# Feed-forward ways up in groups of four channel chunks by 26 products for 32

### Which function is being tuned?

```python
def swiglu(x, w1, w3, w2):
    return (jax.nn.silu(x @ w1) * (x @ w3)) @ w2

h = layer_norm(DN_ALPHA * h + 0.5 * swiglu(h, ffn_w1[i, 0], ffn_w3[i, 0], ffn_w2[i, 0]), ln_g[i, 0], ln_b[i, 0])
# ... the mixing of the layer ...
h = layer_norm(DN_ALPHA * h + 0.5 * swiglu(h, ffn_w1[i, 1], ffn_w3[i, 1], ffn_w2[i, 1]), ln_g[i, 2], ln_b[i, 2])
h = h + (p[i] @ ple_w_proj[i]) * jax.nn.sigmoid(h @ ple_w_gate[i])
```

### What was edited?

A way up of feed-forwards 1, 2 and 3 now makes its first channel pair by plain products of 512 columns (`lead`, four products over eight depth chunks), and the other ten pairs in five groups. A group takes four channel chunks, four depth steps and two token halves, and makes 26 block products where plain ones would be 32; a block product is four matmuls of 256 columns (`w1` and `w3`, each over two depth halves). VectorE makes 28 sums of weight blocks per group, kept three products ahead, and 18 sums of the inputs once per way up. Partial results stay in PSUM banks and are carried on there; ScalarE copies seven of them into another bank (`fork`) and seven into SBUF (`WIDE_HELD`), and VectorE adds fourteen times onto those. A held tile is free for the next group when its gating (`made_at`) is done. The mixed inputs of the way down are made after the last group, not pair by pair.

```diff
+WIDE_FFN, WIDE_GROUPS = (1, 2, 3), 5
+N_PARTS, N_SUMS, N_INPUTS, N_FORKS, N_COPIES, N_ADDED, AHEAD, N_TAIL = 26, 28, 18, 7, 7, 14, 3, 6
...
+    def wide_product(pe, i, u, p, weights, x, x_at, name, fresh):
+        out = opened(pe, g, ("wide", i, u, p))
+        for d in range(2):
+            pe.wait_ge(*x_at(name, d))
+        for half in range(2):
+            for d in range(2):
+                at = (2 * half + d) * P
+                mm = pe.e.matmul(out[:, half * H:(half + 1) * H], weights[:, at:at + P], x(name, d), start=fresh and half == 0 and d == 0,
+                                 stop=half == 1 and d == 1, skip_group_check=True)
+        end(g, mm, ("wide", i, u, p))
+
+    def wide_fork(ac, label, source, scale):
+        for s, value in g.emptied[label]:
+            ac.wait_ge(s, value)
+        ac.e.activation(bank(label), bank(source), ACT.Copy, scale=scale).then_inc(wide_forked, 1)
...
+    def plan_wide(i, u):
+        at = wide_at(i, u)
+        first = wide_block(i, u, 0)
+        g.hold(("wide", i, u, 0), copied_wide(at, 0), bank=0)
+        g.end(("wide", i, u, 0))
...
+        g.hold(("wide", i, u, 2), forked_at(at, 0), bank=0)
...
+        g.hold(("fork", i, u, 4), forked_at(at, 0), bank=2)
+        g.hold(("wide", i, u, 4), copied_wide(at, 2), bank=2)
...
+        g.end(("wide", i, u, 21), blocks=(first + 0, first + 1,))
...
+        g.end(("wide", i, u, 24), blocks=(first + 2,))
...
+        g.end(("wide", i, u, 25), blocks=(first + 3,))
...
+    def tensor_wide(pe, i, u, x, x_at):
...
+        wide_loaded(pe, i, u, 1)
+        wide_product(pe, i, u, 0, raw(3, 1), x, x_at, ("raw", 1, 0), True)
+        pe.wait_ge(*summed_at(at, 0))
+        wide_product(pe, i, u, 1, sums[0], x, x_at, ("sum", 0), True)
+        pe.wait_ge(*summed_at(at, 2))
+        wide_product(pe, i, u, 2, sums[2], x, x_at, ("sum", 2), False)
...
+    def vector_wide_sums(ve, i, u, p):
...
+        if p == 1:
+            wide_loaded(ve, i, u, 0)
+            wide_loaded(ve, i, u, 3)
+            wide_slot_free(ve, before, 1)
+            tt(sums[0], raw(0, 0), raw(0, 1), ALU.add).then_inc(wide_summed, 1)
+        elif p == 2:
+            wide_loaded(ve, i, u, 2)
+            tt(sums[1], raw(1, 0), raw(1, 1), ALU.add).then_inc(wide_summed, 1)
+            wide_loaded(ve, i, u, 1)
+            ve.wait_ge(*summed_at(at, 1))
+            wide_slot_free(ve, before, 10)
+            tt(sums[2], raw(3, 1), sums[1], ALU.add).then_inc(wide_summed, 1)
...
+    def scalar_wide(ac, i, u, p):
+        at, before = wide_at(i, u), wide_before(i, u)
+        if p == 1:
+            ac.wait_ge(*g.done(("wide", i, u, 0)))
+            wide_held_free(ac, before, 7)
+            ac.e.activation(WIDE_HELD[0], bank(("wide", i, u, 0)), ACT.Copy).then_inc(first_copied, 1)
...
+    def vector_wide_out(ve, i, u, p):
...
+        elif p == 26:
+            ve.wait_ge(*g.done(("wide", i, u, 25)))
+            ve.wait_ge(*added_at(at, 1))
+            tt(WIDE_HELD[0], WIDE_HELD[0], bank(("wide", i, u, 25)), ALU.add).then_inc(parts_read, 1)
+            ve.wait_ge(*silu_at(at, 4))
+            wide_make(ve, wide_hidden(u, 1, 1), WIDE_HELD[3][:, 0:H], WIDE_HELD[3], 0.5)
...
+        elif p == 28:
+            ve.wait_ge(*silu_at(at, 7))
+            wide_make(ve, wide_hidden(u, 3, 0), WIDE_HELD[0][:, 0:H], WIDE_HELD[0], 0.5)
...
+    def tensor_wide_ffn(pe, stream, i, h, r, ready):
...
+        for b in FORK_BANKS:
+            out = opened(pe, g, ("cleared", i, b))
+            end(g, pe.e.matmul(out, C("ident"), C("steps"), start=True, stop=True), ("cleared", i, b))
+        lead(pe, stream, g, [("lead", i, q) for q in range(4)], plan[f"ffn{i}_lead"], [h[:, k, :] for k in X_ORDER[i]],
+             lambda n: ready(X_ORDER[i][n]))
+        for u in range(WIDE_GROUPS):
+            tensor_wide(pe, i, u, x, x_at)
...
+    def vector_wide_up(ve, i, h, r, ready):
+        vector_wide_inputs(ve, i, h, r, ready)
+        for p in range(AHEAD):
+            vector_wide_sums(ve, i, 0, p)
+        for u in range(WIDE_GROUPS):
+            for p in range(N_PARTS):
+                if u and p < N_TAIL:
+                    vector_wide_out(ve, i, u - 1, N_PARTS + p)
+                vector_wide_out(ve, i, u, p)
+                if p + AHEAD < N_PARTS:
+                    vector_wide_sums(ve, i, u, p + AHEAD)
+                elif u + 1 < WIDE_GROUPS:
+                    vector_wide_sums(ve, i, u + 1, p + AHEAD - N_PARTS)
...
+    def vector_wide_down(ve, i, r):
...
+        ve.wait_ge(*g.done(("wide", i, WIDE_GROUPS - 1, N_PARTS - 1)))
+        vector_hidden_inputs(ve, i, range(GROUP))
+        vector_mix(ve, unit_of[down_key(i, 0), 0].index)
+        vector_hidden_inputs(ve, i, range(GROUP, 2 * GROUP))
...
-        following = unit_of[key, 0].index + 1
+        following = unit_of[key, 0].index + 1 if c < THIN - 1 else len(units)
```

More of the change, by code:

```diff
@@ L101, in square, with lead_pieces, wide_chunks, wide_pieces @@
     return products
+def lead_pieces(layer, i):
+    order = STRAIGHT if (layer, i) == (1, 0) else IN_PAIRS
+    return [[(name, (layer, i), whole(k), whole(m)) for k in order] for m in (1, 0) for name in ("ffn_w1", "ffn_w3")]
+def wide_chunks(u):
+    return [2 * c + side for c in (1 + 2 * u, 2 + 2 * u) for side in (1, 0)]
+def wide_pieces(layer, i):
+    return [[(name, (layer, i), whole(k + d * KD // 2), whole(wide_chunks(u)[m]))
+             for quarter in WIDE_ORDER for m, k in quarter for name in ("ffn_w1", "ffn_w3") for d in range(2)]
+            for u in range(WIDE_GROUPS)]
 def ffn_pieces(layer, i):
@@ L300, in constants @@
     return c
+WIDE_ORDER = (((0, 1), (0, 2), (2, 2), (3, 3)), ((1, 2), (2, 1), (2, 3), (3, 1)), ((1, 0), (1, 1), (1, 3), (2, 0)), ((0, 0), (0, 3), (3, 0), (3, 2)))
+N_PARTS, N_SUMS, N_INPUTS, N_FORKS, N_COPIES, N_ADDED, AHEAD, N_TAIL = 26, 28, 18, 7, 7, 14, 3, 6
+PAIR_MADE = (4, 7)
+STRAIGHT = tuple(range(KD))
+IN_PAIRS = tuple(k + side * KD // 2 for k in range(KD // 2) for side in range(2))
 class Engine:
@@ L1020, in plan_ffn @@
                     plan_parts(unit_of[down_key(i, n), part_of_k], PARTS[2:] if n < FIRST_LEAD else PARTS)
[L1021 to L1025, removed]
-        g.rotate()
+        g.rotate()
+    wide_summed, wide_forked, wide_gated = sem("wide_summed"), sem("wide_forked"), sem("wide_gated")
+    N_GATED = 2 + 8 * WIDE_GROUPS
@@ new lines, in build_in, with wide_at, wide_before, summed_at @@
+    WIDE_SUMS = [region((64 + 2 * n) * H, T) for n in range(8)] + [region((85 + 2 * n) * H, T) for n in range(5)]
+    WIDE_HELD = [norm[:, n * T:(n + 1) * T] for n in range(4)] + [flat_mixed[:, n * T:(n + 1) * T] for n in range(3)]
+    WIDE_GATE = flat_mixed[:, 3 * T:3 * T + H]
+    def wide_at(i, u):
+        return WIDE_GROUPS * WIDE_FFN.index(i) + u
+    def wide_before(i, u):
+        return (i, u - 1) if u else None
+    def summed_at(at, n):
+        return wide_summed, N_SUMS * at + n + 1
@@ new lines, in forked_at, with wide_count, copied_wide, added_at @@
+    def forked_at(at, n):
+        return wide_forked, N_FORKS * at + n + 1
+    def wide_count(at, what, each):
+        return counts_before(f"ffn{WIDE_FFN[at // WIDE_GROUPS]}")[what] + each * (at % WIDE_GROUPS)
+    def copied_wide(at, n):
+        return first_copied, wide_count(at, 1, N_COPIES) + n + 1
+    def added_at(at, n):
+        return parts_read, wide_count(at, 0, N_ADDED) + n + 1
+    def inputs_at(i, n):
+        return x_mixed, counts_before(f"ffn{i}")[2] + n + 1
+    def lead_gated(i, n):
+        return wide_gated, N_GATED * WIDE_FFN.index(i) + n + 1
@@ new lines, in lead_made, with silu_at, made_at, wide_block @@
+    def lead_made(i, n):
+        return hidden_done, KF // 2 + N_GATED * WIDE_FFN.index(i) + n + 1
+    def silu_at(at, n):
+        return wide_gated, N_GATED * (at // WIDE_GROUPS) + 2 + 8 * (at % WIDE_GROUPS) + n + 1
+    def made_at(at, n):
+        return hidden_done, KF // 2 + N_GATED * (at // WIDE_GROUPS) + 2 + 8 * (at % WIDE_GROUPS) + n + 1
+    def wide_block(i, u, quarter):
+        block, col = places[first_place[f"ffn{i}_wide", u]]
+        assert col == 0
+        return block + quarter
@@ new lines, in wide_raw, with wide_loaded, wide_slot_free @@
+    def wide_raw(i, u, m, k):
+        quarter = [(m, k) in held for held in WIDE_ORDER].index(True)
+        at = wide_block(i, u, quarter) % RING * BLOCK + WIDE_ORDER[quarter].index((m, k)) * 4 * P
+        return ring[:, at:at + 4 * P]
+    def wide_loaded(en, i, u, quarter):
+        block = wide_block(i, u, quarter)
+        en.wait_ge(block_loaded[block % RING], 16 * (block // RING + 1))
+    def wide_slot_free(ve, before, p):
+        if before:
+            ve.wait_ge(*g.done(("wide", *before, p)))
@@ new lines, in wide_held_free, with wide_inputs, wide_input_sums, wide_input_ready @@
+    def wide_held_free(ac, before, n):
+        if before:
+            ac.wait_ge(*made_at(wide_at(*before), n))
+    def wide_inputs(h):
```

(207 more changed lines are left out.)

378 lines of the change are left out of this document (335 added, 43 removed).

### Where does the old version spend its time?

The page is one execution under the profiler, slowest core; times in us unless marked ns, Lnnn a source line. Parts: engine busy times, 40 slices in busy tenths (PEclk is TensorE's granted clock), DMA queues, the critical chain, the costliest instruction groups (busy, mean ns, idle before and its releaser), DMA issues.

```text
span 2966.8 us, 34405 instructions
## 1 busy us (share of the span) xinstructions
PE 2866.2 (97%) x13797; PEld 2239.2 (75%) x13797; DVE 1640.8 (55%) x3628; ACT 465.1 (16%) x1034; POOL 297.3 (10%) x284
## 2 busy tenths in 40 slices
PE   9999999999999999999999899999999999999985
PEld 7888887688888878888864578888876566886321
DVE  7557767775553475554348766554354345664213
ACT  1101011020001020001022421001022364001001
POOL 0000020020000100000101430000100273001110
PEclk9999999999999999999999999999999999999998
DMA  5132333122222222222211112222222201257997
GB/s 222 71 114 86 135 114 109 55 79 99 86 86 100 85 86 85 86 90 95 92 68 57 43 57 91 88 85 86 100 71 92 86 15 60 95 206 289 425 424 325
DMA packets 61732, 351.35 MB, mean 118 GB/s; under 512 B 8576, under 2 KB 14848, under 8 KB 22784
## 3 DMA queue, kind: packets, MB, share of 16 engines
q1 hardware_dynamic: 45184, 322.98, 29.0%
q10 hardware_dynamic: 11776, 17.71, 1.7%
q0 software_dynamic: 4608, 8.40, 0.8%
HBM read 339.62 MB, written 14.16 MB: 119 GB/s over the span
## 4 chain that ended last, share of the span: by engine, by line
PE 89%; DVE 5%; DMA 2%; SPq 2%; ACT 1%; issue 1%; POOL 0%; ACTq 0%; DVEq 0%; POOLq 0%
PE bank L890 66%; PE bank L507 7%; PE bank L3235 2%; DMA ring<-in_weights 2%; PE bank L2116 2%; SPq L3175 2%; PE bank L543 2%; PE bank L516 2%; PE bank L2100 1%; PE bank L2679 1%; PE bank L3254 1%; PE bank L537 1%; PE bank L638 1%; PE bank L2338 0%; PE bank L2329 0%
## 5 line engine op out<-in xcount | busy, mean ns | idle before, releaser
L890 PE MATMUL bank<-area,mixed 128*128 128x256 f32 x2192 | 492.0, 379 | 2.0 <-DVE mixed L912 2.0
L890 PEld LDWEIGHTS bank<-area,mixed 128*128 128x128 f32 x2192 | 416.4, 190 | 59.1 <-DVE mixed L912 2.4
L912 DVE TENSOR_TENSOR mixed<-ring 128x512 f32<-128x512 f32 (+3 forms) x180 | 126.6, 703 | 575.4 <-PE bank L890 568.7
L890 PE MATMUL bank<-buf_a,mixed 128*128 128x256 f32 x1584 | 364.7, 381 | 0.0
L890 PE MATMUL bank<-buf_b,mixed 128*128 128x256 f32 x1600 | 363.3, 379 | 0.0
L890 PE MATMUL bank<-area,ring 128*128 128x256 f32 x1512 | 340.9, 379 | 0.4 <-ACT area L2394 0.3
L890 PEld LDWEIGHTS bank<-buf_b,mixed 128*128 128x128 f32 x1600 | 304.0, 190 | 41.3
L890 PEld LDWEIGHTS bank<-buf_a,mixed 128*128 128x128 f32 x1584 | 302.0, 191 | 41.7 <-DVE mixed L920 0.4
L890 PEld LDWEIGHTS bank<-area,ring 128*128 128x128 f32 x1512 | 287.0, 190 | 40.5 <-ACT area L2394 0.7
L890 PE MATMUL bank<-buf_a,ring 128*128 128x256 f32 x1240 | 287.2, 381 | 8.3 <-DMA buf_a<-in_x 7.4
L890 PE MATMUL bank<-buf_b,ring 128*128 128x256 f32 x1280 | 293.3, 379 | 1.8 <-DVE area L1429 1.3
(11 more groups left out here) (502 smaller groups left out, 3161.7 us busy)
## 6 DMA issues: line engine op xcount, KB each, us to landing
ring<-in_weights SPq DMA_DIRECT2D x236, 1024.0 KB, 4.8
area<-in_weights SPq DMA_DIRECT2D x35, 1024.0 KB, 28.1
buf_b<-in_weights SPq DMA_DIRECT2D x10, 1024.0 KB, 26.9
buf_a<-in_weights SPq DMA_DIRECT2D x8, 1024.0 KB, 25.7
const<-in_weights SPq DMA_DIRECT2D x5, 1024.0 KB, 27.6
norm<-in_weights SPq DMA_DIRECT2D x4, 1024.0 KB, 23.7
mixed<-in_weights SPq DMA_DIRECT2D x4, 1024.0 KB, 27.2
area<-area ACTq DMA_DIRECT2D x20, 128.0 KB, 2.4
```

The source lines that it names most:

```text
L890: mm = pe.e.matmul(b, w[:, k * P:(k + 1) * P], x(INPUT_OF[p], unit.lo + k), start=(unit.key, BANK_OF[p]) not in begun, stop=unit.last and ...
L912: made = tt(unit.mix("S1"), unit.quarter("A21"), unit.quarter("A22"), ALU.add)
```

### How long did it take before?

| what | us |
|---|---|
| median of three runs | 2965.39 |
| span of the profiled execution (no other time of it is recorded) | 2966.8 |
| TensorE busy (97% of the span) | 2866.2 |
| weight loads on TensorE (75%) | 2239.2 |
| VectorE busy (55%) | 1640.8 |
| ScalarE busy (16%) | 465.1 |

### What was expected?

The prediction took TensorE to bound the three changed feed-forwards. Its terms, -40.5 (products) + 3 (clearing) + 36 (boundaries) + 3 (way down) - 3 (sums) = -1.5 us, were shaded down to 2960 us, range 2930 to 2992.

### Faster or slower?

Run time went up by 1.5%.

The kernel takes 3009.18 us (3001.64 to 3019.86), against 2964.71 before: 1.0148 of it, with a 95% interval of 1.0123 to 1.0174. It is 44.5 us slower; 2960 us were forecast. The profiled execution spans 3018.1 us, 51.3 more than the one before.

A forecast was written before the change was run, and what follows sets the result against it.

The forecast's parts named there:

- fewer products: Ways up of the three changed feed-forwards: 250.1 us of products for 263.6, 13.5 less each, 40.5 in all.
- small terms that cancelled: Clearing banks +3 us, start of the way down +3, sums no longer made ahead during the stage before -3.
- No stall inside a group: Within a group, VectorE needs about 32 us, below TensorE's 44.5; sums run three products ahead, so TensorE never waits.
- The wait at a boundary: Between groups, product 2 waits for ScalarE's copy of product 0: 3.0 us at each of twelve boundaries, 36 in all.
- VectorE's overlap: At a group boundary, VectorE overlaps neighbouring operations somewhat, so the 3.3 us wait by the rows was taken as 3.0.
- The shading: On the whole sum of -1.5 us: shaded down to 2960 us because the boundary stall may partly hide.
- clearing: Clearing two banks costs up to 1.7 us each time unless hidden behind the layer norm, say 3 in all.
- the start of the way down: Mixed inputs of the way down, now made at once, add about 1 us per feed-forward, 3 in all.
- sums no longer made ahead: Sums that were made ahead during the stage before no longer are, which gives back about 3 us.
- The forecast's other side: Block loads slow each other, the second lands after 9 us, boundaries stall 5.5 us: about 2993 us; slower had chance 0.36.

### Why was the prediction wrong?

The forecast was 2960 us, by -40.5 us for fewer products, +36 for waits at twelve boundaries between groups, and small terms that cancelled; 3009.18 us came out. **The main cause of the slowdown is the boundary between groups: TensorE stood idle there for 43.8 us in the profiled execution and then ran at the lower clock for a further 28.7 us of lost time.** That execution is the slowest of four (3019.86 us, median 3009.18). Product 2 of a group waited for the copy of product 0, whose buffer the group before had not given free; giving that copy a second buffer brought the kernel to 2962.88 us, and making the first sum need only a block that was already loaded brought it to 2961.17, each from 3009.18.

- *Fewer products, -13.5 us in each of three feed-forwards: right.* With the waits away, the groups ran in one piece of 224.48 us after 27.47 us of plain products, 252 us, where 250.1 had been worked out. From their first product to the end of the way down the three feed-forwards then took 13.2, 11.9 and 14.2 us less than before.
- *No stall inside a group, with VectorE at about 32 us for TensorE's 44.5: right.* VectorE's sums took 0.69 us, its additions 0.68 and its gatings 0.42; with the waits away it was busy 142.8 us of the five groups' 224.5, 28.6 a group. TensorE waited nowhere else in a group.
- *The wait at a boundary, forecast at 3.0 us: right in its mechanism, undersized.* The twelve waits for the copy took 41.4 us, 3.45 each, and two for a late sum 2.4 more: 43.8 us for 36. At the first boundary VectorE could begin its sum 7.7 us after the slot came free (708.42 to 716.16), not 6.8, the sum of an issue of 2.1 us and a load of 4.7; with several loads in flight the median load took 6.1. VectorE's overlap, for which the forecast had taken off 0.3 us, was there: from that sum to the end of the last gating it needed 5.6 us for the 6.2 added up from rows. The shading "because the stall may partly hide" had nothing behind it.
- *What an idle stretch costs beyond itself: missing, a step that failed, and the largest in the profiled execution.* The forecast took a wait for its own length. After each of the twelve waits the products ran slow: where 16 records take 3.69 us, they took 5.2 to 6.6. In the chain of waits the pieces behind a boundary add up to 28.7 us more than the same pieces of the kernel with two buffers (34.79 us, and 41.69 for the last group). The granted clock lay between 0.50 and 0.71 in the 3.5 us behind each wait (0.55 behind the first), and was 1.00 ahead of the first. With 2.6 us of products whose result is unused put into each wait, and product 2 released no earlier, 16 records took 3.69 us at every boundary, the clock stayed at 1.00 behind the first, and the time fell to 2990.1 us, 19.1 less. So a wait on TensorE had a second price here. The Trainium skill says, in "TensorE: Matmul & The Clock Gate", Part 1: The HAM clock gate, that the array is clocked at 1.2 GHz when it has been idle and at 2.4 GHz when it has been busy. This case agrees: 0.55 behind the bare wait, 1.00 behind the filled one.
- *The start of a way up: put at nothing, the other step that failed.* The forecast had no term for it, as if the plain products began with the first chunk of the layer norm's output. Their banks 2 to 5 and the cleared banks 6 and 7 include those that hold the norm's means and scales until its last chunk, so TensorE stood 7.1 us ahead of feed-forward 1 and 8.0 ahead of 3, and lost 3.6 more to the clock, which was granted at 0.52 and 0.56 behind these waits (29.35 for 27.47 us of plain products, 3.58 for 1.88 of clearing). Moving the scales alone gained nothing (3011.97 us), since the means were in the way as well; moving both brought 2988.23 us, 21.0 less. By the medians this step thus weighed about as much as the one before it.
- *Small terms: clearing, 3 us, about right; the start of the way down, 3 us, about twice too much; 3 us given back by sums no longer made ahead, too little.* The clearing took 1.7 us where it was not hidden, in feed-forwards 2 and 3; the start of the way down cost one wait of 0.8 us in each of feed-forwards 1 and 2. What came back outside the feed-forwards is in the account.

The account of the profiled execution: from their first product to the end of the way down the three feed-forwards took 38.8 us longer than before. That is -40.8 for fewer products (what the kernel with all three repairs saved there, without the waits at the way down), +76.2 at the boundaries (the groups of the three ways up against unbroken ones: 43.8 of waits, 28.7 of slow products, 3.7 not taken apart), +1.9 for slow plain products and +1.5 at the way down. The rest of the execution took 12.5 us longer: 15.1 of waits at the two starts, 3.4 of clearing and 1.7 by which one clearing was slow make 20.2, and 7.7 came back. Of these, 1.3 are a wait at the start of feed-forward 2 that is gone; for the rest no run shows the cause. The forecast's other side, 2993 us if the second block landed after 9 us, named the right place and only the idle half of its price.

With all three repairs (two buffers, the first sum from a loaded block, means and scales in other banks) the kernel took 2922.83 us, 1.4% under the kernel before: the change's count of products was worth what was worked out, and the order around it spent all of it and 44 us more.

### What carries over to other kernels?

Price a wait on a busy TensorE at its own length plus the slow products behind it: in the profiled execution here 3.45 us of waiting cost 5.8 on average, and in the repaired kernels waits of 1 to 1.7 us cost only themselves. When a staged pipeline is folded at a boundary, follow each reused buffer back through the in-order engine that frees it; here a load that was late by 2.7 us on VectorE became a stall of 3.7 us on TensorE because a held tile tied the two together, and breaking either link alone brought back 46 to 48 us. And when fixed banks replace rotating ones, list every holder of those banks at that moment: here moving one of two gained nothing.

### What was not expected of the hardware?

- Whether the clock fell was not decided by the length of the wait alone. No wait of up to 1.74 us between groups brought it down; of waits between 3.2 and 3.4 us most did, but some did not. With the norm's scales moved to another bank, product 2 followed a wait of 3.39 us at full rate (16 records in 3.69 us); with means and scales both moved, a wait of 3.22 us was followed by 5.38 us.
- The loss behind a boundary was of two sizes, about 1.7 us and about 2.8. The four runs of the change lie 18.2 us apart (3001.64 to 3019.86), the ten runs of the kernel with two buffers 3.7. The mean granted clock of the four falls as their time rises (0.985 for 3001.64 us, 0.984, 0.980, 0.978 for 3019.86), as it would if more boundaries, or larger losses at them, made the slower ones; only the slowest has a trace, so this is not shown.
- A ScalarE copy from one PSUM bank to another, 128x512, took 0.58 us, as fast as one to SBUF (0.60).
